# Rows of h taken back from the transposed activations on TensorE instead of computed on GpSimd, and buffers shifted by 64 bytes

## The chip, the cores and the metric

The kernel runs on one core of a Trainium2 chip. The metric is the device time of one execution in microseconds (us). All data is float32.

## The reference

One inference step of two trunk layers over 384 tokens (128 prompt tokens and 256 latent tokens) of width 1024. Each layer is a mixer (layer 0: attention and Hyena channels, layer 1: RG-LRU) and then a mixture of 16 experts. What matters here is the input of the mixture: a modulated norm, which the router reads and of which each token's row goes to its two experts.

```python
for l in range(DEPTH):
    sh1, sc1, g1, sh2, sc2, g2 = modulation(cond, l)
    h = rmsnorm(x, norm_g[l, 0]) * (1 + sc1) + sh1
    out = even_mixer(h) if l % 2 == 0 else odd_mixer(h)
    x = x + g1 * out
    h = rmsnorm(x, norm_g[l, 1]) * (1 + sc2) + sh2
    x = x + g2 * moe(h, router_w, router_b, moe_w_gate[l], moe_w_up[l], moe_w_down[l])
```

## The kernel before, in words

One program per engine, written by hand and held together by semaphores. Tokens stand in three chunks of 128 (`TC = 3`); the prompt is chunk 0. Activations exist in two forms: `h` with tokens on partitions (128x1024 for each chunk) and `hT` with channels on partitions (eight blocks of 128 channels by 384 tokens).

The six modulation rows of each layer are made on TensorE from `ada_w`, stored to the DRAM tensor `mod_rows` and read back in two ways: as columns (for work on `hT`), and broadcast to all partitions into `mods` by `mod_load` (L432 to L436), which reads rows 2 to 5 for the prompt and for the latent tokens: two DMAs of 2,048 KB each, issued by GpSimd. Row 2 gates the mixer's output, row 5 the mixture's; rows 3 and 4 are shift and scale of the mixture's input.

At each mixture (`i` = 1 for layer 0, `i` = 3 for layer 1) the order is this. VectorE writes the normed rows to `h` (L1379). TensorE transposes them into six PSUM banks (L643), and ScalarE (L1073) and VectorE (L1387) copy them to `hT`, with scale and shift on the way. TensorE makes the router's scores in two steps (L615, L624), with a ScalarE copy between them (L1079), and ScalarE takes their sigmoid (L1081). VectorE then picks the two experts of each token in a chain of small operations on 128x12 and 128x48 elements, most of them with a drain behind (L1432 to L1455; `rt_gates` is raised at L1455), while TensorE runs seven matmuls without use (`keep_clock(7, 5)`, L605). After `rt_gates`, TensorE computes positions and counts (`pos_mm`, L670, the helper's line is L515), runs three more such matmuls, and branches on a count. VectorE meanwhile reads the positions (from L1473) and builds the first selection matrix `place` (`places(0)`, L1492 and L1495, which raises `p_ready`).

GpSimd, beside that chain, turns the normed rows in `h` into modulated rows, one multiplication and one addition of 128x1024 for each chunk (`h_rows`, L422 to L430). TensorE gathers the experts' tokens by multiplying `h` with `place` (`gather`, L730), and needs both; then the first expert's gate and up matmuls follow (L749).

Expert weights come through SP's queue, three loads of 2,048 KB for each expert, into two sets of buffers in `W`; five of the loads are issued ahead, and the sixth waits until TensorE has used the first (`g_used`, L325). The input projection of layer 0 loads its six blocks `W<-in_a_in_w` on the same queue, two in flight: a block is issued when TensorE is done with the block two before it (L314), and four tiles of TensorE use each block.

All buffers are allocated one behind the other: `const` (608 columns), `rbias` (16), `x`, `h`, `hT`, `mods`, `W` and the rest, whose sizes are multiples of 512 bytes.

Of the kernel before, what the change touches and what calls it, by code (L numbers as in the profile page):

```python
# [12 lines left out]
P = 128  # L13
D = 1024
# [29 lines left out]
def shape_constants():  # L44

    c = {}
    ident = np.eye(P, dtype=np.float32)
    cols = np.arange(GRID_W)
    start = np.clip(cols - WIN_COLS // 2, 0, GRID_W - WIN_COLS)
    inside = (cols[None, :] >= start[:, None]) & (cols[None, :] < start[:, None] + WIN_COLS)  # L50
    mask = np.where(inside, 0.0, -BIG).astype(np.float32)[:, ::-1]
    c["k_const"] = np.concatenate([ident, np.concatenate([mask, mask]),
                                   np.triu(np.ones((P, P), np.float32)), np.ones((P, P), np.float32),
                                   np.tile(np.arange(P, dtype=np.float32) + 1, (P, 1)),
                                   np.tile(NE - np.arange(NE, dtype=np.float32), (P, 1)),
                                   np.tile(np.eye(32, NE, dtype=np.float32), (4, 1))], axis=1)
    zs, decs = [], []
    for L in (LP, LS):
        t = np.linspace(0.0, 1.0, L, dtype=np.float32)[:, None]
        w = (2.0 * math.pi * np.arange(L, dtype=np.float32)[:, None] / L).astype(np.float32)  # L60
        f = np.linspace(1e-4, 15, 16, dtype=np.float32)[None, :]
        zs.append(np.concatenate([t, np.cos(f * w), -np.sin(f * w)], axis=-1))
        lo, hi = math.log(1e-2) / 1.5, math.log(1e-2) / 0.3
        deltas = np.linspace(lo, hi, DB, dtype=np.float32)
        decs.append(np.exp(-t * np.abs(deltas)))
    c["k_z"] = np.ascontiguousarray(np.concatenate(zs).T.astype(np.float32))
    c["k_decay"] = np.concatenate(decs).astype(np.float32)
    for tag, L in (("p", LP), ("s", LS)):
        t, k = np.arange(L)[:, None], np.arange(L)[None, :]
        ang = 2 * np.pi * ((t * (2 * k + 1)) % (4 * L)) / (4 * L)  # L70
        re, im = np.cos(ang), -np.sin(ang)
        c["k_dft_" + tag] = np.concatenate([re, im], axis=1).astype(np.float32)
        c["k_idft_" + tag] = np.concatenate([re.T / L, im.T / L], axis=0).astype(np.float32)
    return c
# [11 lines left out]
u_mm spec_y inv_mm inv_ev  # L86
sc_mm sc_ev at_max at_exp at_nrm pt_mm pt_ev pv_mm pv_ev
out_ld0 out_ld1 half_mm half_ev out_mm out_ev out_x
rt_mm rt_pad rt_part rt_sig rt_gates h_rows col_ld
gu_ld0 gu_ld1 dn_ld0 dn_ld1 g_used0 g_used1 gu_used0 gu_used1 dn_used0 dn_used1  # L90
moe_x mrow_z zero_st pos_mm pos_ready
kv_out
# [7 lines left out]
def build(nc, io):  # L100
    ctx = ExitStack()
    with ctx:
# [8 lines left out]
        gu_used, dn_used = (s["gu_used0"], s["gu_used1"]), (s["dn_used0"], s["dn_used1"])  # L111


        const = sb("const", 128 + 64 + 3 * 128 + 2 * NE)
        ident, cmask = const[:, 0:128], const[:, 128:192]
        tri, ones = const[:, 192:320], const[:, 320:448]
        slot_row = const[:, 448:576]
# [267 lines left out]
        def _(pool):  # L385
# [33 lines left out]
                        r = 16 * c if l == 0 else 32 * c + 16 * g  # L419
                        pool.dma_start(rows_m[r:r + 16, :], mod_d[l, c, v_ * D:(v_ + 2) * D].rearrange("(r p) -> r p", p=P)).then_inc(s["col_ld"], 16)  # L420

            def h_rows(i):  # L422

                pool.wait_ge(s["mod_dma"], 32 * ((i + 1) // 2))
                for c in range(TC):
                    m = min(c, 1)
                    pool.wait_ge(s["tr_mm"], 6 * i + 2 * c + 2)
                    gp.tensor_tensor(h[:, c, :], h[:, c, :], mods[:, m, 4, :], ALU.mult)  # L428
                    pool.drain()
                    gp.tensor_tensor(h[:, c, :], h[:, c, :], mods[:, m, 3, :], ALU.add).then_inc(s["h_rows"], 1)  # L430

            def mod_load(l):  # L432
                pool.wait_ge(s["mod_st"], 128 * (l + 1))
                for c in range(2):
                    pool.dma_start(mods[:, c, 2:6, :], mod_d[l, c:c + 1, 2 * D:6 * D].rearrange("o (v d) -> o v d", v=4)
                                   .broadcast_to([P, 4, D])).then_inc(s["mod_dma"], 16)  # L436

            ada_aux(0, mrow, gt)
            gp.memset(rw[:, :, NE:32], 0.0).then_inc(s["rt_pad"], 1)
# [30 lines left out]
            pool.wait_ge(s["spec_y"], 6)  # L470
            pool.wait_ge(s["zero_st"], 16 * 4)
            ada_aux(1, mrow1, gt1)
            h_rows(1)
            pool.wait_ge(s["ada_row"], 6)
            mod_store(1, mrow1)
            pool.wait_ge(s["modt_ev"], 2)
# [25 lines left out]
            for d in range(2):  # L502
                for g, n in enumerate(("rg_wa", "rg_wx")):
                    src = io[n][0, d].rearrange("(m u) i j -> u i m j", u=2)
                    for u in range(2):
                        pool.dma_start(bd[d][64 * u:64 * u + 64, g, :, 64 * u:64 * u + 64], src[u]).then_inc(s["bd_ld"], 16)
            h_rows(3)
            moe_pool(1)


# [1 line left out]
        def _(pe):  # L512
# [107 lines left out]
            def router_fold(i):  # L620
# [3 lines left out]
                    last = nc.tensor.matmul(ps[:, c, 0:NE], rt_part[:, c * P:(c + 1) * P], fold4, start=True, stop=True)  # L624
                last.then_inc(s["rt_mm"], 1)

            def column_transpose(n, bank):

                pe.wait_ge(s["col_ld"], 32 if n == 32 else 96)
                nc.tensor.transpose(ps[:, bank, 0:n], rows_m[0:n, :], ident[0:n, 0:n]).then_inc(s["modt_mm"], 1)  # L630

            def transposes(i):
                if i:
                    if i < 3:
                        pe.wait_ge(s["modt_ev"], 2)
                    keep_clock(3 if i % 2 else 5, 7 if i == 3 else 6)
                bank = TBANK[i % 2]
                src = z0 if i == 0 else h
                for c in range(TC):
                    pe.wait_ge(s["norm_h"], 3 * i + c + 1)  # L640
                    for half in range(2):
                        for k in range(4):
                            last = nc.tensor.transpose(ps[:, bank[2 * c + half], k * P:(k + 1) * P],  # L643
                                                       src[:, c, (4 * half + k) * P:(4 * half + k + 1) * P], ident)
                        last.then_inc(s["tr_mm"], 1)
                    if i % 2 and c == 2:
                        router(i, 0, 2)
                    if i == 0 and c < 2:
                        ada0([11 + c])
                if i % 2:  # L650
                    router(i, 2, 3)
                    router_fold(i)
                pe.wait_ge(s["tr_act"], 3 * i + 3)
                pe.wait_ge(s["tr_dve"], 3 * i + 3)

            def out_proj(t, ks, first, last):

# [4 lines left out]
                return m_  # L662

            def moe(l):
                keep_clock(7, 5)
                pe.wait_ge(s["rt_sig"], l + 1)
                q = layer_s[l]

                pe.wait_ge(s["rt_gates"], l + 1)
                mm(ps[:, 3, 0:64], [(ones, t1pad[:, 32:96]), (ones, t1pad[:, 16:80]), (ones, t1pad[:, 0:64]),  # L670
                                    (tri, t1pad[:, 48:112])]).then_inc(s["pos_mm"], 1)
                keep_clock(3, 5)
                pe.wait_ge(s["pos_ready"], l + 1)
                with pe.If(pe.value_load(counts[0:1, 2 * NE:2 * NE + 1]) > 2 * CAP):
                    with pe.Fori(0, NBODY) as i:
# [356 lines left out]
        def _(act):  # L1032
# [44 lines left out]
            def moe(l):  # L1077
                act.wait_ge(s["rt_mm"], 2 * l + 1)
                A(rt_part, ps[:, 6, 0:T], ACT.Copy).then_inc(s["rt_part"], 1)  # L1079
                act.wait_ge(s["rt_mm"], 2 * l + 2)  # L1080
                A(R["sc"], ps[:, 0:TC, 0:NE], ACT.Sigmoid).then_inc(s["rt_sig"], 1)  # L1081
                A(small[:, 48 + l:49 + l], eps_c, ACT.Silu)
                q = layer_s[l]
                act.wait_ge(s["pos_ready"], l + 1)
# [210 lines left out]
        def _(v):  # L1295
# [169 lines left out]
            def moe(l, spare):  # L1465
# [40 lines left out]
                    V.tensor_tensor(x[:, c, :], x[:, c, :], total[:, c, :], ALU.add).then_inc(s["moe_x"], 1)  # L1506

                with v.If(v.value_load(counts[0:1, 2 * NE:2 * NE + 1]) > 2 * CAP):
                    v.wait_ge(s["h_rows"], 3 * (l + 1))
                    V.memset(acc, 0.0)  # L1510
                    spare()
                    v.drain()
# [25 lines left out]
                with v.Else():  # L1538
# [39 lines left out]
                            if not last:  # L1578
                                staged(e + 2, b)

                    v.wait_ge(s["h_rows"], 3 * (l + 1))
                    for j in range(1, 3):
                        V.tensor_scalar(slot_j[j], slot_j[0], -float(2 * P * j), None, ALU.add)
                    V.memset(hTc[:, :, :, 2 * T:SLOTS], 0.0)
# [271 lines left out]
```

## Time and profile before

| | us |
|---|---|
| median of three runs (lowest, highest) | 1211.27 (1205.96, 1213.58) |
| the profiled execution, its own time | 1212.38 |
| its span | 1210.5 |
| TensorE busy | 1030.8 (85%) |
| VectorE busy | 369.1 (30%) |
| ScalarE busy | 231.1 (19%) |
| GpSimd busy | 114.9 (9%) |

Times in the profile are microseconds from the span's start. PE is TensorE, PEld its weight load, DVE VectorE, ACT ScalarE, POOL GpSimd, and SP the engine that issues most DMAs; a name with a q is an engine's sequencer or queue. L730 is line 730 of the kernel before. PEclk is the granted clock of TensorE as a share of 2.4 GHz; a matmul of float32 shows as two instructions.

### The profile page before, as it was taken

To read this page: it belongs to the slowest core of one execution; us is meant where nothing else is said; L and a number is where in the kernel's file an instruction comes from. 1 tells how busy PE (TensorE), PEld (TensorE's weight loads), DVE (VectorE), ACT (ScalarE), POOL (GpSimd) and SP (SyncE) were. 2 spreads that over 40 slices of the span, in tenths; PEclk is the share of its full clock that TensorE was granted. 3 is DMA by queue.
4 is the path that set the end of the run, shared out by engine and by line. 5 is a ranking of instruction groups with operands and counts; after the bars stand their busy time and mean duration, and the time that the engine had idled before them with its cause. 6 is when DMAs were issued, how large, how long until landed. Compare 5 with 4: busy or idle time off the path is not lost.

```text
span 1210.5 us, 14337 instructions
## 1 busy us (share of the span) xinstructions
PE 1030.8 (85%) x5384; PEld 557.6 (46%) x5385; DVE 369.1 (30%) x749; ACT 231.1 (19%) x448; POOL 114.9 (9%) x140
## 2 busy tenths in 40 slices
PE   5998899888996899997888649996968998999771
PEld 1343555444543565654444335553435654655330
DVE  4533200546557510000000074378273000000006
ACT  1320100002403011110001141793130111011002
POOL 5030600030004010000000130000040000000001
PEclk9999989998998899998899869998989999999985
DMA  9989760456737298999999952211093999999984
GB/s 324 409 239 290 291 200 15 157 176 243 280 137 278 87 335 299 397 396 397 397 396 397 332 204 75 70 70 70 0 344 125 352 395 395 395 385 399 398 321 165
DMA packets 121051, 321.81 MB, mean 266 GB/s; under 512 B 8777, under 2 KB 9962, under 8 KB 114268
## 3 DMA queue, kind: packets, MB, share of 16 engines
q1 hardware_dynamic: 105584, 286.33, 63.5%
q0 software_dynamic: 6752, 22.72, 6.1%
q10 hardware_dynamic: 8652, 11.89, 2.8%
q8 instruction: 43, 0.70, 0.2%
q14 instruction: 20, 0.16, 0.0%
HBM read 304.56 MB, written 16.36 MB: 265 GB/s over the span
## 4 chain that ended last, share of the span: by engine, by line
PE 64%; DMA 16%; DVE 6%; ACT 5%; SPq 3%; issue 2%; DVEq 2%; POOL 0%; ACTq 0%
PE ps L515 20%; PE ps L749 18%; DMA W<-in_moe_w_up 9%; PE ps L660 7%; PE ps L781 6%; PE ps L730 5%; DMA mods<-in_ada_w 3%; DMA W<-in_a_in_w 2%; PE ps L545 2%; PE ps L532 2%; SPq L333 1%; SPq L328 1%; DVE x L1627 1%; DMA W<-y_rows,row_i 1%; DVEq L1626 1%
## 5 line engine op out<-in xcount | busy, mean ns | idle before, releaser
L515 PE MATMUL ps<-hT,W 128*128 128x384 f32 (+1 forms) x596 | 203.4, 501 | 7.9 <-DMA W<-in_a_in_w 4.5
L749 PE MATMUL ps<-W,hT 128*64 128x256 f32 x1280 | 154.9, 405 | 26.0 <-DMA W<-in_moe_w_up 25.4
L515 PEld LDWEIGHTS ps<-hT,W 128*128 128x128 f32 x596 | 114.9, 194 | 96.3 <-issue 15.4
L749 PE MATMUL ps<-W,mods 128*64 128x256 f32 x1152 | 134.1, 393 | 17.5 <-DMA W<-in_moe_w_up 13.7
L781 PE MATMUL ps<-W,mods 128*64 128x512 f32 x608 | 139.1, 604 | 6.4 <-ACT mods L1136 6.4
L1566 DVE TENSOR_TENSOR mods<-mods,ps 128x256 f32<-128x256 f32 x38 | 15.5, 420 | 404.8 <-ACT mods L1126 404.8
L749 PEld LDWEIGHTS ps<-W,hT 128*64 128x64 f32 x1280 | 97.6, 146 | 79.4 <-issue 40.5
L749 PEld LDWEIGHTS ps<-W,mods 128*64 128x64 f32 x1152 | 85.3, 142 | 62.6 <-issue 26.2
L660 PE MATMUL ps<-W,hT 128*128 128x512 f32 x192 | 86.0, 605 | 10.3 <-DVE hT L1802 9.2
L781 PEld LDWEIGHTS ps<-W,mods 128*64 128x64 f32 x608 | 43.8, 139 | 82.7 <-issue 79.3
L730 PE MATMUL ps<-E,h 128*128 128x256 f32 x288 | 64.7, 382 | 4.1 <-ACT mods L1111 2.4
L660 PEld LDWEIGHTS ps<-W,hT 128*128 128x128 f32 x192 | 36.5, 193 | 57.4 <-issue 55.8
L730 PEld LDWEIGHTS ps<-E,h 128*128 128x128 f32 x288 | 53.9, 190 | 15.9 <-issue 9.0
L487 POOL DMA_INDIRECT W<-y_rows,row_i x6 | 5.9, 984 | 527.7 <-DMA y_rows<-hT 526.4
L1126 ACT ACTIVATE mods<-ps 128x256 f32<-128x256 f32 x32 | 12.3, 383 | 167.0 <-PE ps L749 167.0
L428 POOL TENSOR_TENSOR h<-h,mods 128x1024 f32<-128x1024 f32 x6 | 14.5, 2418 | 262.2 <-PE ps L643 262.2
L515 PE MATMUL ps<-W 64*128 64x128 f32 (+5 forms) x180 | 33.6, 381 | 2.1 <-DVE W L1669 2.1
L605 PE MATMUL ps<-const 128*128 128x512 f32 x62 | 33.7, 695 | 1.6 <-DVE W L1403 0.8
L1157 ACT ACTIVATE hT<-ps 128x512 f32<-128x512 f32 x32 | 19.1, 596 | 82.7 <-PE ps L781 82.7
L545 PE MATMUL ps<-mods,scT 128*2 128x512 f32 x192 | 26.0, 623 | 8.8 <-DMA mods<-in_ada_w 8.6
L515 PE MATMUL ps<-h,W 128*128 128x512 f32 (+1 forms) x108 | 31.9, 458 | 1.5 <-ACT W L1208 0.8
L515 PEld LDWEIGHTS ps<-W 64*128 64x128 f32 (+2 forms) x180 | 24.5, 199 | 17.9 <-issue 10.9
(276 smaller groups left out, 914.3 us busy)
## 6 DMA issues: line engine op xcount, KB each, us to landing
W<-in_moe_w_gate SPq DMA_DIRECT2D x32, 2048.0 KB, 14.6
W<-in_moe_w_up SPq DMA_DIRECT2D x32, 2048.0 KB, 16.6
W<-in_moe_w_down SPq DMA_DIRECT2D x32, 2048.0 KB, 17.5
mods<-in_ada_w SPq DMA_DIRECT2D x30, 1024.0 KB, 5.1
W<-in_ada_w SPq DMA_DIRECT2D x18, 1024.0 KB, 10.1
W<-in_a_in_w SPq DMA_DIRECT2D x6, 2048.0 KB, 14.5
mods<-mod_rows POOLq DMA_DIRECT2D x4, 2048.0 KB, 10.9
W<-in_c_in_w SPq DMA_DIRECT2D x4, 2048.0 KB, 14.5
```

Source lines behind the costliest of these rows:

```text
L428: gp.tensor_tensor(h[:, c, :], h[:, c, :], mods[:, m, 4, :], ALU.mult)
L515: last = nc.tensor.matmul(out, a, b, start=(i == 0), stop=(i == len(pairs) - 1))
L532: last = nc.tensor.matmul(ps[32 * j:32 * j + 2, b, :], lhs, ada_w0[p % NR][:, j * 512:(j + 1) * 512], start=(k == 0), stop=(k == KD - 1))
L545: last = nc.tensor.matmul(ps[32 * j:32 * j + 2, 7 - b % 2, :], lhs, ada_w1[p % 2][:, j * 512:(j + 1) * 512], start=(k == 0), stop=(k == KD ...
L605: nc.tensor.matmul(ps[:, bank, :], ident, const[:, 0:512], start=True, stop=True)
L660: m_ = nc.tensor.matmul(ps[:, t, :], catT[:, k, c * P:(c + 1) * P], wout[:, k, half * 512:(half + 1) * 512], start=first and k == ks[0], s ...
L730: last = nc.tensor.matmul(ps[:, bank, col:col + 2 * P], h[:, c, P * (4 * (u % 2) + k):P * (4 * (u % 2) + k) + P], place[:, u // 2 % 2, c, ...
L749: last = nc.tensor.matmul(ps[64 * fh:64 * fh + 64, B_GU[r], col:col + 256], tok[:, k // 4, k % 4, :], w[:, k, 256 * fh:256 * fh + 256], st ...
L781: last = nc.tensor.matmul(ps[64 * dh:64 * dh + 64, B_DN[r], :], actT_h[:, r, k % 2, 64 * (k // 2):64 * (k // 2) + 64], wd[b][:, k, 512 * d ...
L1126: A(silu_h[:, 0, :], ps[:, B_GU[0], 0:256], ACT.Silu).then_inc(q["silu_ev"], 1)
L1157: A(y_h[:, b, 0, :], ps[:, B_DN[0], :], ACT.Copy).then_inc(q["y_ev"], 1)
L1566: return V.tensor_tensor(act_h[:, r, :], silu_h[:, r, :], ps[:, B_GU[r], 256:512], ALU.mult)
```

## The change

In `h_rows` GpSimd's six operations of each layer go. TensorE transposes `hT` back to rows behind the router's second step, eight transposes for each chunk into two PSUM banks, and ScalarE copies each chunk to `h` behind the sigmoid. Banks 4 and 5 serve chunks 0 and 2, so the last eight transposes wait for the first copy; banks 0 and 1 hold the router's scores, so chunk 1 waits for the sigmoid. TensorE waits for all three copies ahead of the positions. The seven idle matmuls ahead of `rt_gates` go, and of the three behind the positions one stays (`keep_clock(n, bank)`, L601, runs n such matmuls). `mod_load` reads rows 2 and 5 alone. `const` grows by 16 columns of zeros (64 bytes), which moves every buffer behind it by 64 bytes, so that `x` and those after it lie a multiple of 512 bytes behind the start of `const`. Two waits of VectorE on `h_rows` go (the wait of TensorE covers them).

```diff
-        const = sb("const", 128 + 64 + 3 * 128 + 2 * NE)
+        const = sb("const", 128 + 64 + 3 * 128 + 2 * NE + 16)
...
-            def h_rows(i):
-
-                pool.wait_ge(s["mod_dma"], 32 * ((i + 1) // 2))
-                for c in range(TC):
-                    m = min(c, 1)
-                    pool.wait_ge(s["tr_mm"], 6 * i + 2 * c + 2)
-                    gp.tensor_tensor(h[:, c, :], h[:, c, :], mods[:, m, 4, :], ALU.mult)
-                    pool.drain()
-                    gp.tensor_tensor(h[:, c, :], h[:, c, :], mods[:, m, 3, :], ALU.add).then_inc(s["h_rows"], 1)
-
             def mod_load(l):
                 pool.wait_ge(s["mod_st"], 128 * (l + 1))
                 for c in range(2):
-                    pool.dma_start(mods[:, c, 2:6, :], mod_d[l, c:c + 1, 2 * D:6 * D].rearrange("o (v d) -> o v d", v=4)
-                                   .broadcast_to([P, 4, D])).then_inc(s["mod_dma"], 16)
+                    pool.dma_start(mods[:, c, 2:6:3, :], mod_d[l, c:c + 1].rearrange("o (v d) -> o v d", v=6)[:, 2:6:3]
+                                   .broadcast_to([P, 2, D])).then_inc(s["mod_dma"], 16)
...
+            def h_rows(i):
+
+                for c in range(TC):
+                    bank = 0 if c == 1 else 4
+                    if c == 1:
+                        pe.wait_ge(s["rt_sig"], i // 2 + 1)
+                    if c == 2:
+                        pe.wait_ge(s["h_rows"], 3 * (i // 2) + 1)
+                    for k in range(KD):
+                        last = nc.tensor.transpose(ps[:, bank + k // 4, P * (k % 4):P * (k % 4) + P], hT[:, k, c * P:(c + 1) * P], ident)
+                    last.then_inc(s["hr_mm"], 1)
...
                     router(i, 2, 3)
                     router_fold(i)
-                pe.wait_ge(s["tr_act"], 3 * i + 3)
-                pe.wait_ge(s["tr_dve"], 3 * i + 3)
+                    h_rows(i)
+                if i % 2 == 0:
+                    pe.wait_ge(s["tr_act"], 3 * i + 3)
+                    pe.wait_ge(s["tr_dve"], 3 * i + 3)
...
             def moe(l):
-                keep_clock(7, 5)
                 pe.wait_ge(s["rt_sig"], l + 1)
                 q = layer_s[l]
 
                 pe.wait_ge(s["rt_gates"], l + 1)
+                pe.wait_ge(s["h_rows"], 3 * (l + 1))
                 mm(ps[:, 3, 0:64], [(ones, t1pad[:, 32:96]), (ones, t1pad[:, 16:80]), (ones, t1pad[:, 0:64]),
                                     (tri, t1pad[:, 48:112])]).then_inc(s["pos_mm"], 1)
-                keep_clock(3, 5)
+                keep_clock(3, 1)
...
                 A(R["sc"], ps[:, 0:TC, 0:NE], ACT.Sigmoid).then_inc(s["rt_sig"], 1)
+                for c in range(TC):
+                    bank = 0 if c == 1 else 4
+                    act.wait_ge(s["hr_mm"], 3 * l + c + 1)
+                    A(h[:, c, :], ps[:, bank:bank + 2, :].rearrange("p b n -> p (b n)"), ACT.Copy).then_inc(s["h_rows"], 1)
                 A(small[:, 48 + l:49 + l], eps_c, ACT.Silu)
```

## Rows read from the trace of the kernel before

**Rows 1.** Page of the profile, its first line

```profile
span 1210.5 us, 14337 instructions
```

**Rows 2.** Chain of waits in order of time: start us, us, what

```profile
127.03 25.09 DMA W<-in_a_in_w
...
404.52 10.60 PE ps L730 x48
```

**Rows 3.** Issues and packets of DMA between 127 and 153 us: KB each, median us to landing

```profile
DMA packets 2145, 9.14 MB, mean 351 GB/s; under 512 B 143, under 2 KB 175, under 8 KB 1887
mods<-mod_rows POOLq DMA_DIRECT2D x2, 2048.0 KB, 12.9
```

**Rows 4.** Timeline of TensorE, layer 0's input projection: start us, us, instructions, idle before

```profile
116.41 31.23 PE L515 MATMUL ps<-hT,W 128*128 128x384 f32 x96
152.16 33.27 PE L515 MATMUL ps<-hT,W 128*128 128x384 f32 x94 [4.53 <-DMA W<-in_a_in_w]
```

**Rows 5.** Busy time in stretches: PE, PEld, DVE, ACT, POOL, then PEclk, DMA share, GB/s

```profile
161.00:172.00 11.00, 11.00 (x35) 6.46 (x34) 0.00 (x0) 0.98 (x2) 0.00 (x0) 1.00 0.47 157
423.00:558.00 135.00, 129.75 (x920) 77.74 (x918) 11.89 (x25) 16.88 (x34) 6.03 (x12) 1.00 0.96 360
558.00:665.00 107.00, 86.51 (x584) 45.89 (x580) 6.28 (x15) 10.21 (x23) 0.00 (x0) 0.89 1.04 396
929.00:1008.00 79.00, 75.88 (x502) 47.23 (x500) 3.81 (x9) 10.32 (x18) 0.00 (x0) 0.98 1.00 375
1008.00:1165.00 157.00, 139.91 (x1014) 75.72 (x1012) 10.75 (x26) 16.77 (x39) 0.00 (x0) 0.97 1.04 395
```

**Rows 6.** Timeline of VectorE at layer 0's router: start us, us, instructions

```profile
380.35 0.21 DVE L1432 TENSOR_TENSOR E<-E,rbias 128x48 f32<-128x48 f32 x1 [4.04 <-ACT E L1081]
...
388.05 2.22 DVE L1415 TENSOR_TENSOR E<-E,const 128x12 f32<-128x12 f32 x1
...
397.08 0.21 DVE L1455 TENSOR_TENSOR E<-E 128x48 f32<-128x48 f32 x1
...
399.41 0.19 DVE L1473 TENSOR_TENSOR_SCAN E<-const,ps 128x16 f32<-128x16 f32 x1 [1.01 <-PE ps L515]
...
402.09 1.28 DVE L1495 SCALAR_TENSOR_TENSOR E<-E 128x256 f32<-128x256 f32 x3
```

**Rows 7.** The same timeline at layer 1's router

```profile
888.76 2.18 DVE L1432 TENSOR_TENSOR E<-E,rbias 128x48 f32<-128x48 f32 x1 [3.04 <-ACT E L1081]
...
898.34 0.17 DVE L1415 TENSOR_TENSOR E<-E,const 128x12 f32<-128x12 f32 x1
...
902.98 0.21 DVE L1455 TENSOR_TENSOR E<-E 128x48 f32<-128x48 f32 x1
...
905.31 0.19 DVE L1473 TENSOR_TENSOR_SCAN E<-const,ps 128x16 f32<-128x16 f32 x1 [1.01 <-PE ps L515]
```

**Rows 8.** Timeline of GpSimd, last row operation of each layer

```profile
390.39 2.34 POOL L430 TENSOR_TENSOR h<-h,mods 128x1024 f32<-128x1024 f32 x1
895.90 2.34 POOL L430 TENSOR_TENSOR h<-h,mods 128x1024 f32<-128x1024 f32 x1
```

**Rows 9.** Timeline of TensorE at layer 1's router, as above

```profile
880.24 2.78 PE L643 MATMUL ps<-const,h 128*128 128x128 f32 x24
903.34 1.94 PE L515 MATMUL ps<-E,const 128*128 128x64 f32 x8 [8.75 <-DVE E L1455]
910.82 10.60 PE L730 MATMUL ps<-E,h 128*128 128x256 f32 x48 [1.22 <-issue]
```

**Rows 10.** Timeline of ScalarE, a copy of 128x1024 out of two PSUM banks

```profile
409.98 1.02 ACT L1111 ACTIVATE mods<-ps 128x1024 f32<-128x1024 f32 x1 [28.15 <-PE ps L730]
```

**Rows 11.** Stretches behind layer 1's router, columns as in the stretches above

```profile
902.00:904.00 2.00, 0.67 (x4) 0.70 (x4) 1.46 (x8) 0.00 (x0) 0.00 (x0) 0.50 1.06 409
908.00:910.00 2.00, 1.60 (x3) 0.26 (x2) 1.90 (x6) 0.00 (x0) 0.00 (x0) 0.86 0.14 49
```

More of the change, by code:

```diff
@@ L55, in shape_constants @@
                                    np.tile(NE - np.arange(NE, dtype=np.float32), (P, 1)),
-                                   np.tile(np.eye(32, NE, dtype=np.float32), (4, 1))], axis=1)
+                                   np.tile(np.eye(32, NE, dtype=np.float32), (4, 1)),
+                                   np.zeros((P, 16), np.float32)], axis=1)
     zs, decs = [], []
@@ L88 @@
 out_ld0 out_ld1 half_mm half_ev out_mm out_ev out_x
-rt_mm rt_pad rt_part rt_sig rt_gates h_rows col_ld
+rt_mm rt_pad rt_part rt_sig rt_gates h_rows hr_mm col_ld
 gu_ld0 gu_ld1 dn_ld0 dn_ld1 g_used0 g_used1 gu_used0 gu_used1 dn_used0 dn_used1
@@ L472, in _ @@
             ada_aux(1, mrow1, gt1)
-            h_rows(1)
             pool.wait_ge(s["ada_row"], 6)
@@ L506, in _ @@
                         pool.dma_start(bd[d][64 * u:64 * u + 64, g, :, 64 * u:64 * u + 64], src[u]).then_inc(s["bd_ld"], 16)
-            h_rows(3)
             moe_pool(1)
@@ L1508, in moe @@
                 with v.If(v.value_load(counts[0:1, 2 * NE:2 * NE + 1]) > 2 * CAP):
-                    v.wait_ge(s["h_rows"], 3 * (l + 1))
                     V.memset(acc, 0.0)
@@ L1579, in body @@
                                 staged(e + 2, b)
-                    v.wait_ge(s["h_rows"], 3 * (l + 1))
                     for j in range(1, 3):
```

## The prediction

> **What bounds the kernel now.** I read the chain of waits first, then the stretches by busy time, then the timelines of the three places that the diff touches. The span is 1210.5 us [rows 1]; the profiled execution took 1212.4, 1.1 above the median of the three runs, and the sum below is made against 1212.4.
>
> In both mixtures TensorE and the weight loads are bound together: TensorE is busy for 130 of 135 us and 76 of 79 early on, and later the DMA share is 1.04 at 395 to 396 GB/s, with TensorE idle for 20.5 and 17.1 us of 107 and 157 [rows 5]. None of that work is changed. Both begin with the same event, though, the first gather (L730), since the sixth weight load waits for the first expert's matmuls. Whatever brings the first gather forward brings all of the mixture forward by as much.
>
> The gather waits for `place`, which waits for the positions, which wait for `rt_gates`, the end of VectorE's small operations. The reader is to see one thing there: the same operation has two prices. L1415 takes 2.22 us in layer 0 and 0.17 in layer 1 [rows 6, 7]. In layer 0 it starts at 388.05, while GpSimd is at its row operations, the last of which ends at 392.73; in layer 1 it starts at 898.34, just after GpSimd's last has ended at 898.24 [rows 8]. L1432 is the mirror image: 0.21 us in layer 0 and 2.18 in layer 1. About 2.2 us is the length of one GpSimd operation (2.34). So VectorE's operations stand behind GpSimd's one by one, and this is on the chain.
>
> The third place is layer 0's input projection. A block of `W<-in_a_in_w` is issued at 127.03 and takes 25.09 us [rows 2], beside 4 MB of `mods` [rows 3]. TensorE, done with its tiles at 147.64, idles for 4.53 us and goes on at 152.16 [rows 4].
>
> **The change, part by part.**
>
> *GpSimd out of the router.* From L1432 to the end of L1455 the chain takes 16.94 us in layer 0 (380.35 to 397.29) and 14.43 in layer 1 (888.76 to 903.19) [rows 6, 7]. Undisturbed, it is this: from L1415 to the end, as layer 1 shows, 4.85 us for 18 steps, 0.27 each; the four other steps ahead of L1415 at 0.27 are 1.1; the six additions without a drain between them are at most 0.17 each (the 128x12 operation), 1.0. That is 6.95 us, so 10.0 us go in layer 0 and 7.5 in layer 1. If the six additions overlap, it is 0.5 more each.
>
> *The new path to h.* 24 transposes took 2.78 us at 2.4 GHz, 0.93 for a chunk [rows 9], and a copy of 128x1024 takes 1.02 [rows 10]. Chunk 0, its copy, chunk 2 (which waits for that copy) beside chunk 1's copy, and chunk 2's copy are 0.93 + 1.02 + 1.02 + 1.02, about 4.0 us behind the router's second step. At 1.2 GHz the transposes set the pace: 3 x 1.86 + 1.02 = 6.6. Both lie beside VectorE's 6.95, so I take nothing; the cover is thin at the low clock, and every microsecond past it is paid in full, as TensorE now waits for the copies ahead of the positions, with VectorE's `places(0)` queued behind. ScalarE's table load for the first expert moves behind the copies; its next work is over 20 us off [rows 10]. GpSimd's queue gains nothing: behind its rows it waits for VectorE's last modulation rows anyway.
>
> *The idle matmuls behind the positions.* `place` is ready at 402.09 + 1.28 = 403.37, but the gather starts at 404.52 [rows 2, 6]; in layer 1, with the same 3.96 us from L1473, at 909.27 against 910.82 [rows 7, 9]. Two matmuls fewer can give back at most 1.15 and 1.55 us, or nothing if the branch on the count takes that long by itself. I take half, 1.4 together.
>
> *The idle matmuls ahead of them.* They are off the chain, so taking them out gains nothing, but it touches the clock. Now TensorE stands idle for 8.75 us, the positions run at 1.2 GHz, and the clock is back by 908 to 910, with the idle matmuls as the work that it came back under [rows 9, 11]; the gather runs at 2.4, 10.60 us. After the change the idle gap is shorter (about 3 us, from the last transpose to `rt_gates`), but less work stands ahead of the gather. The cost lies between nothing and the whole gather at half rate, 10.6 us in each layer. I take 1.5 in each, 3.0: in layer 1 the low clock lasted some 5 us from 903.34, of which positions and the one matmul left cover about 3.5.
>
> *mod_load halved.* 2.1 MB less at the stretch's mean of 351 GB/s [rows 3] is 6.0 us, and the block would land at 146.1 instead of 152.1, ahead of 147.64. Then the 4.53 us of idling go, and the slow clock behind them too: the 94 instructions from 152.16 took 33.27 us, where the 96 before took 31.23 [rows 4], so 30.6 at the same rate, 2.7 us lost. Together 7.2. The bounds are nothing (if the other queue's bytes come before the block anyhow) and 7.2. I take 7.2, because 6.0 us of relief stand against 4.5 needed. Next late would be the block after it, issued at about 148 and needed four tiles, 20.8 us, later; the DMA share is 0.47 by 161 to 172 [rows 5], so it has landed. In layer 1 the halved load lies beside a projection that waits for no DMA.
>
> *The shift by 64 bytes.* No row shows one buffer at two places. The loads run at 395 to 396 GB/s, and the best stretch of weight loads in these rows at 409 [rows 5, 11]; were all pieces to run at 409, 3.3% would go from the 264 us where the DMA sets the pace, 8.7 us, and the same share may be lost as well. I take nothing, as a shift of each row's start alters no piece's size. The Trainium skill (DMA: Bandwidth & Descriptors, "How a descriptor splits into AXI transactions") says that a transfer that starts off a 256-byte boundary also fetches the bytes below its start; by that, a move onto the boundary would shorten each piece, by an estimate up to 6 beats of 70 for 2 KB, and a move from one place off the boundary to another would not. No row shows on which side of it a buffer lies.
>
> Sum: -10.0 - 7.5 - 1.4 + 3.0 - 7.2 = -23.1; 1212.4 - 23.1 = 1189.3, so **1189**.
>
> **Rivals.**
>
> *The block is late all the same.* 1189 + 7.2 = **1196**. For it: the projection's loads and GpSimd's run side by side, and the zero stores behind `mods` may move up into the gap. Against it: the sum of bytes. Chance 0.13.
>
> *The clock stays at 1.2 GHz through the gathers.* Both gathers take 10.6 us longer; in place of the 3.0 charged, 1189 - 3 + 21 = **1207**. For it: seven plus two matmuls that kept TensorE busy are gone. Against it: the gap that brought the clock down was 8.75 us, and it becomes a third of that. The Trainium skill (TensorE: Matmul & The Clock Gate, Part 1) calls the throttled clock the default, which activity releases; that speaks for this case, and the trace agrees, with 0.50 behind the gap [rows 11]. Chance 0.08.
>
> *DMA pieces run faster on the shifted buffers.* 1189 - 8.7 = **1180**, from the rates above. The rule on the boundary speaks for it if the shift lands on one. Chance 0.08.
>
> *DMA pieces run slower on the shifted buffers*, the case on the other side. The loads are near saturation in all four stretches of the mixtures, 135 + 107 + 79 + 157 = 478 us [rows 5]. From 4.9% on (396 GB/s falling to 377) the loss of 23 us eats the gain: **1213** at 5%. Nothing in the profile speaks for a loss of that size. Chance 0.04.
>
> *VectorE's long operations are not GpSimd's doing*, so the router keeps its length: 1189 + 17.5 = **1206**. Against it stand the mirrored pairs, L1415 and L1432. Chance 0.03.
>
> **How the numbers follow.** The forecast has 0.64, with a range of its own from 1183 to 1195 (its clock term, its additions and its branch). With the late block and the faster pieces that is 0.85; 1176 to 1203 takes these in. About 1% (12 us) is what a measurement of this kernel can tell from no change. Faster by more than that, under 1199: the forecast, the faster pieces, and 0.11 of the late block, 0.83. Within 1%: the two cases at 1206 and 1207, the rest of the late block and half of the slower pieces and of what is not listed, 0.14. Slower: 0.03.
>
> **What would show it.** Right: no L1432 to L1455 operation over 0.3 us, and about 7 us from the sigmoid to `rt_gates` in both layers; three ScalarE copies of about 1 us that end ahead of `rt_gates`; from L1432's start to the gather some 13.6 us in layer 0 (now 24.2) and 13.8 in layer 1 (now 22.1); no idling of TensorE for `W<-in_a_in_w` near 147; the later stretches of the mixtures still at 395 GB/s. Wrong: TensorE waiting for a copy of h ahead of the positions; a gather of well over 12 us; 25 us for that block again; a rate of the weight loads that differs by over 2% either way. The forecast is wrong above all if two of these come together.

## The result, and the profile after

| | before | after |
|---|---|---|
| median of ten runs each, us (lowest, highest) | 1212.24 (1205.96, 1213.88) | 1199.55 (1197.85, 1204.39) |
| ratio, 95% interval | | 0.9905 (0.989 to 0.992) |
| the profiled execution, its own time | 1212.38 | 1200.63 |

The gain is 12.7 us between the medians, where 23.1 were forecast. The time lies in the wide range, 10.6 us above the forecast and 4.6 above the upper end of the likeliest case's own range. By the ratio it is faster by just under 1%, to which the prediction gave 0.14.

The page of the profile after, its first line and the row of the queue that carries instructions (packets, MB, share of 16 engines):

```profile
span 1198.8 us, 14361 instructions
...
q8 instruction: 43, 0.70, 0.2%
```

The span is 11.7 us shorter [rows 1]. The 43 packets of the second row are 16 KB each (0.70 MB by 43); they will matter below.

In the timeline of VectorE (start us, us, instructions, then the idle time before and who ended it) L1439 opens the chain in each layer's router and L1462 ends it, and L1480 is the scan that opens the work behind the positions. Layer 0 has three rows more, for later: the six additions (L1443), a short stop (L1418), and the operations that complete `place` (L1502). L1439 was L1432 in the kernel before, L1462 was L1455, L1480 was L1473, L1502 was L1495.

```profile
372.07 0.21 DVE L1439 TENSOR_TENSOR E<-E,rbias 128x48 f32<-128x48 f32 x1 [4.02 <-ACT E L1084]
372.35 0.63 DVE L1443 TENSOR_TENSOR E<-E 128x12 f32<-128x12 f32 x6
...
377.43 0.20 DVE L1418 TENSOR_REDUCE E<-E 128x3 f32<-128x48 f32 x1 [0.43 <-issue]
...
378.83 0.21 DVE L1462 TENSOR_TENSOR E<-E 128x48 f32<-128x48 f32 x1
...
381.12 0.19 DVE L1480 TENSOR_TENSOR_SCAN E<-const,ps 128x16 f32<-128x16 f32 x1 [0.97 <-PE ps L504]
...
383.81 1.28 DVE L1502 SCALAR_TENSOR_TENSOR E<-E 128x256 f32<-128x256 f32 x3
...
876.66 0.21 DVE L1439 TENSOR_TENSOR E<-E,rbias 128x48 f32<-128x48 f32 x1 [4.08 <-ACT E L1084]
...
883.07 0.21 DVE L1462 TENSOR_TENSOR E<-E 128x48 f32<-128x48 f32 x1
...
885.35 0.19 DVE L1480 TENSOR_TENSOR_SCAN E<-const,ps 128x16 f32<-128x16 f32 x1 [0.97 <-PE ps L504]
```

The chain takes 6.97 us in layer 0 and 6.62 in layer 1, where it took 16.94 and 14.43 [rows 6, 7]. The new path to `h`, in the timeline of ScalarE:

```profile
373.61 1.02 ACT L1088 ACTIVATE h<-ps 128x1024 f32<-128x1024 f32 x1 [1.58 <-PE ps L625]
375.03 1.94 ACT L1088 ACTIVATE h<-ps 128x1024 f32<-128x1024 f32 x2 [0.39 <-PE ps L625]
...
879.91 1.94 ACT L1088 ACTIVATE h<-ps 128x1024 f32<-128x1024 f32 x2 [0.68 <-PE ps L625]
```

The last copy ends at 376.97 and 881.85, some 2 and 1.4 us before the chain does. It is hidden, as costed.

The timeline of TensorE: the input projection (first row), the transposes back to rows, positions, idle matmuls and gather of layer 0 (four rows), the idle matmuls and the gather of layer 1 (three rows). L733 was L730, L594 was L605.

```profile
115.27 72.51 PE L504 MATMUL ps<-hT,W 128*128 128x384 f32 x224
...
371.63 4.24 PE L625 MATMUL ps<-const,hT 128*128 128x128 f32 x24
379.14 1.94 PE L504 MATMUL ps<-E,const 128*128 128x64 f32 x8 [3.27 <-DVE E L1462]
380.87 4.75 PE L594 MATMUL ps<-const 128*128 128x512 f32 x6
388.90 13.63 PE L733 MATMUL ps<-E,h 128*128 128x256 f32 x48 [3.28 <-DVE E L1502]
...
885.11 5.22 PE L594 MATMUL ps<-const 128*128 128x512 f32 x6
893.18 0.57 PE L733 MATMUL ps<-E,h 128*128 128x256 f32 x1 [2.85 <-DVE E L1502]
897.33 11.72 PE L733 MATMUL ps<-E,h 128*128 128x256 f32 x47 [3.58 <-issue]
```

Three things are to be seen. The projection runs through, with no idle time near 147 us. The idle matmuls behind the positions are still six instructions, that is three matmuls. And the gather does not start when `place` is ready: the scan is at 381.12, the gather at 388.90, 7.78 us later, where it was 5.11 [rows 2, 6]; in layer 1 it is 7.83 against 5.51 [rows 7, 9], and there TensorE stops again after one single instruction, half a matmul.

The account by stages, from the timelines of the two profiled executions (where two numbers stand, layer 0 and layer 1):

| stage | forecast | measured |
|---|---|---|
| start to L1432's start, layer 0 (`mod_load`) | -7.2 | -8.3 |
| L1432's start to the scan, layers 0 and 1 | -10.0, -7.5 | -10.0, -7.9 |
| scan to the gather's start | -1.4 for both together | +2.7, +2.3 |
| the second stop, layer 1 (4.15 less one instruction of 0.22) | 0 | +3.9 |
| the gathers' own length | +3.0 for both together | +3.0, +1.3 |
| everything else, as the remainder | 0 | +1.2 |
| sum | -23.1 | -11.8 |

The profile credits GpSimd's removal with 17.9 us, and between the scan and the end of the gather 13.2 us are lost again. The first row of the table varies between executions: the chain's first row in layer 0 starts between 372.07 and 376.39 in the seven kernels here that have the halved `mod_load` (374.65 in the mean) and between 380.35 and 381.20 in the three with the full one (380.80), so the -8.3 is the favourable end of a gain of some 6.2 us.

### The profile page after: what moved, and what is told of

Same layout as the page of the kernel before. It is cut to its first block, busy times and chain, and to the rows that moved or that the text cites. A ratio compares the mean times of both kernels' runs of the same rounds, so it can differ in the third digit from the quotient of the medians.

```text
span 1198.8 us, 14361 instructions
## 1 busy us (share of the span) xinstructions
PE 1031.7 (86%) x5404; PEld 563.2 (47%) x5405; DVE 351.6 (29%) x749; ACT 237.0 (20%) x454; POOL 85.6 (7%) x128
## 4 chain that ended last, share of the span: by engine, by line
PE 65%; DMA 13%; SPq 6%; DVE 6%; ACT 5%; issue 3%; DVEq 2%; POOL 0%; ACTq 0%
PE ps L504 21%; PE ps L752 18%; DMA W<-in_moe_w_up 7%; PE ps L663 7%; PE ps L784 6%; PE ps L733 6%; DMA mods<-in_ada_w 3%; SPq L329 3%; SPq L334 2%; PE ps L521 2%; PE ps L534 2%; DVE x L1632 1%; DVEq L1631 1%; DMA W<-y_rows,row_i 1%; SPq L327 1%
## 5 line engine op out<-in xcount | busy, mean ns | idle before, releaser
L504 PE MATMUL ps<-hT,W 128*128 128x384 f32 (+1 forms) x596 | 198.4, 492 | 3.0 <-ACT hT L1076 3.0
L752 PE MATMUL ps<-W,mods 128*64 128x256 f32 x1152 | 132.8, 391 | 18.9 <-DMA W<-in_moe_w_up 15.5
L784 PE MATMUL ps<-W,mods 128*64 128x512 f32 x608 | 141.6, 613 | 7.0 <-ACT mods L1143 7.0
L1572 DVE TENSOR_TENSOR mods<-mods,ps 128x256 f32<-128x256 f32 x38 | 15.5, 420 | 406.1 <-ACT mods L1133 406.1
L663 PE MATMUL ps<-W,hT 128*128 128x512 f32 x192 | 87.3, 613 | 10.3 <-DVE hT L1807 9.2
L733 PE MATMUL ps<-E,h 128*128 128x256 f32 x288 | 69.4, 401 | 12.1 <-DVE E L1502 6.1
L733 PEld LDWEIGHTS ps<-E,h 128*128 128x128 f32 x288 | 57.0, 201 | 25.9 <-issue 17.7
L1133 ACT ACTIVATE mods<-ps 128x256 f32<-128x256 f32 x32 | 12.2, 382 | 167.7 <-PE ps L752 167.7
L1118 ACT ACTIVATE mods<-ps 128x1024 f32<-128x1024 f32 x12 | 12.3, 1024 | 86.9 <-PE ps L733 86.9
L1058 ACT ACTIVATE h<-x 128x1024 f32<-128x1024 f32 x12 | 12.7, 1057 | 79.8 <-DVE x L1412 55.1
```

Of the source, the lines that this page charges most:

```text
L504: last = nc.tensor.matmul(out, a, b, start=(i == 0), stop=(i == len(pairs) - 1))
L663: m_ = nc.tensor.matmul(ps[:, t, :], catT[:, k, c * P:(c + 1) * P], wout[:, k, half * 512:(half + 1) * 512], start=first and k == ks[0], s ...
L733: last = nc.tensor.matmul(ps[:, bank, col:col + 2 * P], h[:, c, P * (4 * (u % 2) + k):P * (4 * (u % 2) + k) + P], place[:, u // 2 % 2, c, ...
L752: last = nc.tensor.matmul(ps[64 * fh:64 * fh + 64, B_GU[r], col:col + 256], tok[:, k // 4, k % 4, :], w[:, k, 256 * fh:256 * fh + 256], st ...
L784: last = nc.tensor.matmul(ps[64 * dh:64 * dh + 64, B_DN[r], :], actT_h[:, r, k % 2, 64 * (k // 2):64 * (k // 2) + 64], wd[b][:, k, 512 * d ...
L1058: A((h if i else sq_junk)[:, c, :], x[:, c, :], ACT.Square, accum_out=ss[:, c:c + 1])
```

## What starts the gather

The rows name `place` (L1502) as the releaser, but `place` is done at 385.09 (383.81 + 1.28). TensorE's branch on the count stands ahead of the gather: the gather is in the `Else` part, and the program jumps over the body of the `If` to reach it. In layer 0 of the kernel before, the DMA view from 400 to 401.8 us and from 401.8 to 403 (40 slices of 0.03 us in the row that begins with DMA) shows this:

```profile
DMA packets 0, 0.00 MB, mean 0 GB/s; under 512 B 0, under 2 KB 0, under 8 KB 0
...
DMA  0090090000000000000000000000000000000000
...
q8 instruction: 1, 0.02, 6.0%
q14 instruction: 1, 0.01, 2.6%
```

The DMA engines are silent, then a 16 KB packet of instructions comes (the 9 in the third slice, 401.88), and the gather starts at 404.52 [rows 2], 2.6 us behind it. The other 9 is a packet of 8 KB on a second instruction queue, q14. That q8 is TensorE's queue is read from its packets, which keep this distance to TensorE's first instruction behind the branch in every kernel below. The kernel after, from 382 to 386 us, and then from 386.2 to 386.4:

```profile
q1 hardware_dynamic: 692, 1.57, 105.0%
...
q1 hardware_dynamic: 17, 0.07, 87.1%
q8 instruction: 1, 0.02, 35.7%
q14 instruction: 1, 0.01, 13.0%
```

Here the weight loads (q1) fill the DMA engines, no instruction packet moves for four microseconds, and the one of q8 comes at 386.26, again 2.6 us ahead of the gather. In layer 1 packets come at 890.46 and 894.77, 2.7 and 2.6 us before the first instruction and before the other 47.

So the theory became: **behind the branch TensorE's next instructions have to be fetched by DMA, and the fetch is slower while weight loads are in flight.** In the kernel before, VectorE's slow chain had let the loads finish first, in layer 1 only just: there they moved 406 GB/s from 904 to 907 us, the scan was at 905.31, and the packet came at 908.11 as they ran out. With a fast chain the fetch falls among them. A second part: the second stop of layer 1 is the fetch of the next 16 KB, and depends on where the code happens to be cut. The rivals were the idle matmuls (the prediction's reading), the low clock, and the shift by 64 bytes.

## The experiments

Each ratio is to the kernel before, run beside it.

**e4_late: the old kernel, with loads among its fetches.**

```diff
                 sp.wait_ge(s["out_x"], TC * (l + 1))
                 if l == 1:
                     sp.wait_ge(s["fin_out"], 16)
+                sp.wait_ge(s["rt_sig"], l + 1)
```

> The kernel before, with all five weight loads ahead of each mixture held on SP until ScalarE's sigmoid, so that the DMA is busy with them until well behind the branch. Theory 1 (the instruction fetch behind the branch stands behind weight loads): the gather starts some 2.5 us later after the positions in each layer, with a second stop of up to 4 us inside, and the clock falls meanwhile; 5 to 15 us longer than the kernel before. Theory 2 (the branch's time does not depend on DMA): the gathers start as before, 404.5 and 910.8, and the time stays within 3 us, as the first expert's weights still land ahead of their use.

Measured: 1219.79 us (1218.98 to 1220.24), ratio 1.0067 (1.0051 to 1.0084). Its gathers, in TensorE's timeline:

```profile
407.26 12.19 PE L731 MATMUL ps<-E,h 128*128 128x256 f32 x48 [3.09 <-DVE E L1496]
...
918.74 12.29 PE L731 MATMUL ps<-E,h 128*128 128x256 f32 x48 [2.77 <-DVE E L1496]
```

They start 7.89 and 7.78 us behind the scan (399.38, 910.96), where the kernel before has 5.11 and 5.51. No line of the change is in this kernel: loads in flight alone make the wait, and the gathers 1.6 and 1.7 us longer besides. The second stop inside a gather, which was thought possible for this run, did not come: both gathers run in one piece.

**e1_hold: the new kernel, with two loads held until the gather is under way.** SP issues wu[1] and wd[0] only after `pc_mm`, which rises at half of the gather's 48 instructions (in layer 0 SP goes on at 395.1), so that the first three loads are done by the fetch. (The body of the `If`, which is jumped over here, counts `pc_mm` up too.)

```diff
                 gate_up(0, 0)
-                with sp.Fori(0, NBODY - 1) as i:
+                sp.wait_ge(g_used[1], NBODY * l + 1)
+                sp.dma_start(wg[1], wg_d[NE * l + 1]).then_inc(gu_ld[1], 16)
+                sp.wait_ge(layer_s[l]["pc_mm"], 1)
...
+                with sp.Fori(1, NBODY - 1) as i:
...
                 with pe.If(pe.value_load(counts[0:1, 2 * NE:2 * NE + 1]) > 2 * CAP):
+                    pe.sem_inc(q["pc_mm"], 1)
```

> The changed kernel, with the last two of the five weight loads that are issued ahead of a mixture (up weights of the second expert, down weights of the first) held on SP until the first gather has ended. Theory 1 (behind the positions TensorE branches, its next instructions come by DMA, and that fetch stands behind weight loads in flight): in both layers the DMA is quiet by the time of the branch, the gather starts 4.2 to 4.6 us after the positions are ready as in the kernel before (now 6.9 and 7.0), and the 3.6 us stop behind layer 1's first gather matmul goes; the gathers end some 3 us earlier in layer 0 and some 6 in layer 1, and as the held loads then end a little later, 3 to 9 us come off 1199.6. Theory 2 (the branch takes about 7 us whenever TensorE reaches it this early, whatever the DMA does): the gathers start where they do now, and the time is the same or up to 4 us longer.

Measured: 1194.35 (1192.56 to 1195.18), ratio 0.9858 (0.9841 to 0.9876), 5.2 us under the kernel after.

```profile
389.66 10.60 PE L742 MATMUL ps<-E,h 128*128 128x256 f32 x48 [1.33 <-issue]
...
890.34 11.97 PE L742 MATMUL ps<-E,h 128*128 128x256 f32 x48 [3.50 <-issue]
```

Layer 0 does what the theory says: 5.62 us behind the scan (384.04), at full length. Layer 1 does not: 8.46 us behind its scan (881.88). But there two instruction packets, at 884.20 and 887.96, precede the first matmul. The first is prompt, and the second, 2.4 us ahead of the gather, can be read as the stop that the kernel after has behind its first instruction, now ahead of it, if the added instructions moved the place where the code is cut. This asked for a run that moves it further.

**e5_hold_shift: the same, with ten matmuls that are never run.** They stand in the body of layer 1's `If`, which is jumped over, and move the code behind it.

```diff
                 with pe.If(pe.value_load(counts[0:1, 2 * NE:2 * NE + 1]) > 2 * CAP):
+                    if l == 1:
+                        keep_clock(10, 1)
                     pe.sem_inc(q["pc_mm"], 1)
```

> As e1_hold, with ten more idle matmuls in TensorE's program at the head of layer 1's branch that is not taken, so nothing more is executed, but the code of the branch that is taken lies some 40 instructions further on. Theory 1a (layer 1's second stop comes where a 16-KB piece of TensorE's program ends right behind the branch's target): one fetch is enough ahead of layer 1's first gather, which starts 5 to 5.6 us after VectorE reads the positions (8.46 in e1_hold), and some 3 us come off e1_hold: about 1191. Theory 1b (the second stop is caused by the DMA alone): layer 1's gather starts at 8.5 again and the time is that of e1_hold.

Measured: 1187.11 (1185.24 to 1188.89), ratio 0.9797 (0.977 to 0.9823). The idle matmuls and the gather of each layer:

```profile
381.55 4.70 PE L602 MATMUL ps<-const 128*128 128x512 f32 x6
386.91 10.60 PE L744 MATMUL ps<-E,h 128*128 128x256 f32 x48 [0.66 <-issue]
...
879.27 5.01 PE L602 MATMUL ps<-const 128*128 128x512 f32 x6
884.43 10.60 PE L744 MATMUL ps<-E,h 128*128 128x256 f32 x48
```

Both gathers start 5.12 and 4.91 us behind the scan and take 10.60, with one fetch each. The DMA view from 382.6 to 384.1 us, and then from 384.1 to 384.3:

```profile
DMA packets 0, 0.00 MB, mean 0 GB/s; under 512 B 0, under 2 KB 0, under 8 KB 0
...
q8 instruction: 1, 0.02, 35.0%
```

The DMA engines are silent again ahead of the packet, as in the kernel before. From scan to the gather's end it is 15.7 and 15.5 us, against 21.4 and 23.7 in the kernel after, 13.9 less; the medians differ by 12.4, so the held loads cost little later, by this difference some 1.5 us. It is 7.2 us under e1_hold, where some 3 were expected; the stretches from scan to the gather's end give 5.4 of them. This version beats both kernels.

**e6_shift: the ten unrun matmuls alone**, without the hold.

```diff
                 with pe.If(pe.value_load(counts[0:1, 2 * NE:2 * NE + 1]) > 2 * CAP):
+                    if l == 1:
+                        keep_clock(10, 1)
```

> The changed kernel with the same ten idle matmuls in the branch that is not taken, and no weight load held. Theory 1a: the first gather of layer 1 still starts 7.8 us after the positions are read, since the weight loads are in flight, but the stop of 3.6 us behind its first matmul goes: about 1196. Theory 1b: stop and time as in the changed kernel, 1199.6.

Measured: 1197.87 (1188.27 to 1198.22), ratio 0.9856 (0.9801 to 0.991).

```profile
894.47 13.20 PE L735 MATMUL ps<-E,h 128*128 128x256 f32 x48 [3.66 <-DVE E L1504]
```

The second stop is gone, with nothing else changed: 48 instructions in one piece. The start is as late as before, 7.69 us behind the scan, since the loads are in flight. The whole gather takes 13.20, against 15.87 from first to last instruction in the kernel after and 11.9 without the stop, so 1.3 us came back as a longer gather. In the median the gain is 1.7 us; one of the four runs took 1188.27 and the others 1197.6 to 1198.2, so the size stays uncertain.

**e7_one_idle: what the prediction thought the change did.**

```diff
-                keep_clock(3, 1)
+                keep_clock(1, 1)
```

> The changed kernel with one idle matmul behind the positions instead of the three that it runs. If those matmuls held the gather back, as the forecast's 1.4 us had it: the gather starts 1 us earlier in each layer and the time is 1 to 3 us shorter. If the instruction fetch sets the gather's start: it starts 7.8 us after the positions are read as before, and with less work ahead of it at the low clock the time is the same or up to 4 us longer.

Measured: 1200.42 (1195.24 to 1201.62), ratio 0.9889 (0.9852 to 0.9926), the same as the kernel after. Layer 1:

```profile
888.68 2.02 PE L594 MATMUL ps<-const 128*128 128x512 f32 x2
896.57 12.66 PE L733 MATMUL ps<-E,h 128*128 128x256 f32 x48 [5.88 <-DVE E L1502]
```

Two idle matmuls fewer are 3.2 us of work fewer (5.22 to 2.02), and the gather still starts 7.65 us behind the scan; the time turns into idling, 5.88. The packet comes at 893.90, 3.2 us after the last idle matmul, so it does not wait for these either. The idle matmuls do not hold the gather. (The second stop is absent here too. The instructions taken out move the code the other way; that this took it away is inferred.)

**e8_hold_shift_idle: e5 with two idle matmuls ahead of the positions**, against the low clock.

```diff
+                keep_clock(2, 6)
                 pe.wait_ge(s["rt_gates"], l + 1)
```

> As e5_hold_shift, with two idle matmuls of TensorE ahead of its wait for rt_gates, in a PSUM bank that is free there. If the gap ahead of the positions is what brings the clock down: the positions and the gathers of both layers run at 2.4 GHz, the gather's 48 matmuls take 10.6 us, and 1 to 3 us come off e5_hold_shift. If the clock is down for the gap behind the positions or not at all: within 1 us of e5_hold_shift.

Measured: 1188.82 (1186.61 to 1189.82), ratio 0.9809 (0.9783 to 0.9834): no gain over e5.

```profile
878.70 1.10 PE L512 MATMUL ps<-E,const 128*128 128x64 f32 x8 [0.85 <-DVE E L1474]
...
885.12 12.29 PE L745 MATMUL ps<-E,h 128*128 128x256 f32 x48 [2.69 <-issue]
```

The positions do run at 2.4 GHz (1.10 us for 1.94), but the gather stays 5.29 us behind the scan. What TensorE saved it stands idle for, 2.69 us, and the gather lost clock. Neither expectation came whole: layer 0's gather took 10.60 us and layer 1's 12.29, and the 1 to 3 us did not come off. For the idle matmuls the run shows the same as e7, now with the DMA engines quiet: they end earlier, and the gather does not start earlier.

**e2_fullmod: `mod_load` as before, the rest as after.**

```diff
-                    pool.dma_start(mods[:, c, 2:6:3, :], mod_d[l, c:c + 1].rearrange("o (v d) -> o v d", v=6)[:, 2:6:3]
-                                   .broadcast_to([P, 2, D])).then_inc(s["mod_dma"], 16)
+                    pool.dma_start(mods[:, c, 2:6, :], mod_d[l, c:c + 1, 2 * D:6 * D].rearrange("o (v d) -> o v d", v=4)
+                                   .broadcast_to([P, 4, D])).then_inc(s["mod_dma"], 16)
```

> The changed kernel, with mod_load reading rows 2 to 5 again as in the kernel before. If the halved load is what freed layer 0's input projection: TensorE idles for 4 to 5 us near 147 us for a block of the input weights, and the time is 7 to 9 us longer than that of the changed kernel (about 1208). If the gain there has another cause (the shifted buffers): no idling, within 2 us of the changed kernel.

Measured: 1205.75 (1201.9 to 1209.94), ratio 0.9948 (0.9933 to 0.9964), 6.2 us above the kernel after.

```profile
152.15 43.03 PE L504 MATMUL ps<-hT,W 128*128 128x384 f32 x128 [4.52 <-DMA W<-in_a_in_w]
```

The wait for the block is back to a hundredth of a microsecond [rows 4], so this part is worth about 6 us, a little less than the 7.2 costed and the 7 to 9 expected. In the two profiles the projection ends at 195.18 and 187.78, 7.4 us apart.

**e3_nopad: without the 16 columns.**

```diff
-        const = sb("const", 128 + 64 + 3 * 128 + 2 * NE + 16)
+        const = sb("const", 128 + 64 + 3 * 128 + 2 * NE)
```

> The changed kernel without the 16 columns of zeros, so all buffers lie where they lay before. If the shift does nothing: within 2 us of the changed kernel, weight loads at 395 to 397 GB/s in both. If it speeds the loads (page rule on 256-byte boundaries): 5 us or more longer than the changed kernel, with the loads' rate 1% or more lower.

Measured: 1201.46 (1197.71 to 1203.88), ratio 0.9915 (0.9897 to 0.9932), the same as with them within the intervals. Two stretches of the mixtures at full load in it (columns as in [rows 5]: PEclk, DMA share and GB/s at the end):

```profile
540.00:650.00 110.00, 92.00 (x648) 49.85 (x650) 6.26 (x15) 10.00 (x23) 0.00 (x0) 0.92 1.04 396
985.00:1140.00 155.00, 142.19 (x1040) 77.27 (x1038) 10.76 (x26) 16.77 (x39) 0.00 (x0) 0.97 1.04 396
```

And in the kernel after, with a stretch behind layer 0's positions:

```profile
545.00:652.00 107.00, 84.48 (x586) 44.93 (x580) 6.28 (x15) 10.20 (x23) 0.00 (x0) 0.93 1.04 396
...
996.00:1150.00 154.00, 138.18 (x1000) 74.69 (x996) 10.77 (x26) 16.10 (x39) 0.00 (x0) 0.95 1.04 393
...
382.00:386.00 4.00, 3.62 (x6) 1.18 (x4) 3.56 (x13) 0.00 (x0) 0.00 (x0) 0.65 1.05 392
```

396 and 396 GB/s without the columns, 396 and 393 with them, 396 and 395 before [rows 5]: no effect of the shift is seen, and one of more than 1% on these rates is out.

Fetch and gather in one table (layer 0, layer 1; the packet is the first of q8 behind the scan):

| kernel | loads in flight at the fetch | scan to packet | scan to gather | 48 instructions of the gather |
|---|---|---|---|---|
| before | no; until just before it | 2.5, 2.8 | 5.1, 5.5 | 10.6, 10.6 |
| e4_late | yes | 5.2, 5.1 | 7.9, 7.8 | 12.2, 12.3 |
| after | yes | 5.1, 5.1 | 7.8, 7.8 | 13.6, 15.9 with the stop |
| e1_hold | no | 3.0, 2.3 | 5.6, 8.5 (second packet) | 10.6, 12.0 |
| e5_hold_shift | no | 2.4, 2.3 | 5.1, 4.9 | 10.6, 10.6 |
| e7_one_idle | yes | 5.1, 5.0 | 7.8, 7.7 | 13.6, 12.7 |
| e8_hold_shift_idle | no | 2.4, 2.3 | 5.2, 5.3 | 10.6, 12.3 |

## Why the prediction was right or wrong

**Right: GpSimd out of the router.** The chain was put at 6.95 us undisturbed and came out at 6.97 and 6.62. That layer 0 meets it to 0.02 is luck: the six additions took 0.63 us and not 1.0, and a stop of 0.43 us by "issue" made up for it. The reading of the mirrored pairs, L1415 and L1432, carried it; the rival that VectorE's long operations were not GpSimd's doing is out.

**Right: the new path to `h` is hidden**, and **the shift is worth nothing**. Both rivals on the buffers fall with e3. The rule of the Trainium skill that the prediction weighed (DMA: Bandwidth & Descriptors, "How a descriptor splits into AXI transactions") is that bytes below a start off a 256-byte boundary are fetched too; the rates here, within 1% of each other, show no effect of it.

**Right in mechanism: `mod_load`.** The block comes in time and the 4.53 us go. The term was 7.2; the medians of e2 and after give 6.2, as do the starts of the chain in the ten kernels. The rival of the late block (1196) is out, though its time came nearer to the result than the forecast did.

**Wrong: "the idle matmuls behind the positions".** This step failed, in two ways. It misread the diff: `keep_clock(3, 5)` became `keep_clock(3, 1)`, which alters the PSUM bank only, so all three matmuls stay (six instructions at L594); what stands ahead of the prediction on that is wrong. And it took them for the cause. The 1.15 and 1.55 us between `place` and the gather were read as idle matmuls or the branch, and the bounds were a gain or nothing; that the same gap could grow was not among them. What the runs showed in its place: the gather's start follows the fetch of instructions behind the branch, 2.4 to 3.0 us behind its packet, even in the kernel before, where [rows 9] name "issue" as what ended TensorE's idle time. The forecast was -1.4 in both layers together; measured were +2.7 and +2.3, and +3.9 for the second stop, 10.3 us worse. That is nearly all of the 11.3 us between the forecast sum and the measured one. e4 makes the wait in the old kernel, e1 takes it out of layer 0 and e5 out of both layers, and e7 and e8 show that the idle matmuls do not set the gather's start, with loads in flight or without.

**Mis-sized: the clock.** 3.0 us were charged for both gathers; 3.0 and 1.3 were paid. TensorE stood idle for 3.27 us ahead of the positions, which took 1.94 us as in [rows 9], at 1.2 GHz; the kernel before had that too. The later fetch adds a second gap of 3.28 us, and the gather behind it runs at less than full rate. The granted clock as the gather starts, third number from the end, in the kernel after and in the kernel before:

```profile
388.00:390.00 2.00, 1.10 (x3) 0.95 (x4) 1.55 (x9) 0.00 (x0) 0.00 (x0) 0.55 0.99 397
```

```profile
404.00:406.00 2.00, 1.53 (x8) 1.35 (x8) 1.85 (x7) 0.00 (x0) 0.00 (x0) 1.00 0.03 8
```

In e5, with a gap of 0.66, the gather ran at 10.60 although its positions too took 1.94 us. The rival of a clock at 1.2 GHz through the whole gathers (10.6 us each) did not come, only part of it. What decides for a single gather is not settled: in e8 a gap of 2.64 left layer 0's at 10.60, and one of 2.69 gave 12.29 in layer 1.

**Why no rival had it.** The sum moved the whole router forward by up to 10 us and asked what that uncovers on the engines (the copies, the idle gap), but not what it now meets on the DMA engines. The weight loads' issue did not move with the chain: the first load of layer 0's mixture is issued 10.9 us ahead of the chain's first row in both kernels (369.5 and 361.2). And they had been over just in time for the fetch, with no packet from 400 to 401.8 us in layer 0 and a last 16% of q1 from 908 to 909 in layer 1. The chances left no room for this either: the six cases have 0.64, 0.13, 0.08, 0.08, 0.04 and 0.03, which add up to 1.00, although the text counts with "what is not listed".

## What to carry to other kernels

When a chain ahead of a branch gets shorter, look at what the code behind the branch needs from the DMA engines: the instruction queue's packets in the DMA view, their distance to the next matmul, and which loads are in flight then. An idle time that ends by "issue", or by a releaser that had long been done, can be such a place; holding back the loads that aren't needed yet was worth 5.2 us here, and 12.4 with the code moved as well. And read the arguments of a helper in the diff before pricing it: here the second one was a bank, not a count.

## What was not expected of the hardware

- **A branch costs TensorE a fetch.** In all ten kernels a packet of 16 KB on the instruction queue comes 2.4 to 3.0 us ahead of the first instruction of the gather, in both layers. With the DMA engines quiet, or just falling quiet, it comes 2.3 to 3.0 us behind the scan, beside loads at some 390 GB/s (392 in the stretch from 382 to 386 us above) 5.0 to 5.2. The Trainium skill (Runtime: NRT & Kernel Launch, "Instruction fetch mechanics") says that a taken branch to a target outside the pages at hand has to wait for a DMA of the target's page; the trace agrees, with 16 KB per packet, and the runs add that the loads in flight put off the packet by 2.3 to 2.8 us (e4 against the kernel before, the kernel after against e5). Whether the packet waits behind the loads in the DMA engines or its request comes late was not tried.
- **TensorE can stop for 4 us more behind the branch, depending on where the code lies.** In layer 1 of the kernel after, it stops for 3.58 us behind one instruction until the next packet has come; e2 and e3, whose TensorE code is the same, stop there too (5.1 and 5.4 us from the first instruction to the second, against 4.15). The same section of the Trainium skill calls the crossing from one 16 KB block to the next mostly hidden; just behind a branch it was not, and the measurement decides. Ten matmuls that never run took the stop away (e6), two idle matmuls fewer in each layer did too (e7), and with one more instruction in each layer a second packet came ahead of the gather (e1). That the stop lies at a block's end is inferred from this, since no row shows the addresses.
